# A two-layer decoder on one NeuronCore: the end of a layer in another order, the first slab by chunks, the mask on diagonal blocks

## The chip, the core and the metric

The kernel runs on one NeuronCore of a Trainium2 chip. TensorE multiplies matrices into PSUM (eight banks of 128 x 512 float32); VectorE (DVE), ScalarE (ACT) and GpSimd (POOL) do the elementwise work; SyncE (SP) issues most transfers. Each engine has its own stream of instructions, and they meet at semaphores. The metric is the device time of one execution in microseconds, the median of several runs.

## The reference

A trunk of two layers over 256 tokens of width 1024, in float32. All weights come from HBM; the experts are by far the most of them.

```python
def reference(x, ...):
    h = layer_norm(x, ln_in_g, ln_in_b)
    for l in range(DEPTH):
        mix = hybrid_mixer(h, w_in[l], w_out[l], ...)
        h = layer_norm(DEEPNORM_ALPHA * h + mix, ln_mix_g[l], ln_mix_b[l])
        ffn = grouped_moe(h, w_router, router_bias, w_gate[l], w_up[l], w_down[l])
        h = layer_norm(DEEPNORM_ALPHA * h + ffn, ln_ffn_g[l], ln_ffn_b[l])
    return h
```

`hybrid_mixer` projects h with w_in (1024 x 2560) and splits the columns: eight heads of causal attention with rotary q and k (one block of 256 keys, so plain causal attention here), a gated part with a causal 128 x 128 matrix, and a convolution part (sigmoid gate, 31 causal taps per channel, layer norm, SiLU). The three are joined and projected with w_out. `grouped_moe` gives each token two of 16 experts, each silu(h @ gate) * (h @ up) @ down with an inner width of 512.

## The kernel before

Tokens stand in two blocks of 128 rows (b = 0, 1). A ring of nine slots of 2 MB (`ring`) takes all large weights in the order of their use; SyncE issues a transfer into a slot as soon as TensorE has counted up `used` for it. Per layer there are five column slabs of w_in, two of w_out, and 48 units of expert weights (eight pairs of experts, six units each).

**Start of a layer.** The normalised rows (`normal`, signalled with `norm_ready`, one per block) are transposed by TensorE in `turn`: eight 128 x 128 transposes per block into two banks. `scaled_columns` brings them to `xT` with gain and shift, ScalarE the chunks 0 to 3 of each block, VectorE the chunks 4 to 7; each counts up its semaphore (`tr_act`, `tr_dve`) once per block. TensorE waits for both counts of block 1 in `wait_xT` (line 687) and then multiplies the first slab (lines 690 to 698), for which it needs all eight chunks of 128 channels in turn, for four groups of 128 columns. These are the two inputs of the convolution; ScalarE's sigmoid (line 972) waits for `used`, and VectorE's gate and 62 tap operations (lines 1418 to 1437) follow.

**Attention.** Scores are added in PSUM onto a causal mask that TensorE writes first, as a product of the identity and `mask_bf` in bf16. For the second block of queries (line 742) it writes both halves of the keys for two heads per bank, 512 columns, of which the first half of each head is zero.

**Experts.** Each pair of experts works on 128 slots: TensorE gathers tokens, multiplies gate and up, transposes, multiplies down (into banks 5 and 6), and `combine` spreads the result back to the 256 rows in four parts k (half n = k // 2 of the columns, block b = k % 2), each of two matmuls (`y_hi`, `y_lo`), in banks 7, 4, 7, 4. ScalarE makes `y_hi`, VectorE `y_lo` (line 1392). VectorE adds each part to `acc` (`add_back`, line 1355) and, after the last pair, takes statistics of it (`sum_stats`, line 1362); a bank is reused when `added` says so. Behind the eight pairs every engine compares the fullest expert's count with 64 (`If(n > SLOTS)`) and goes through further rounds only if it is larger; in this execution it is not, and TensorE, VectorE and ScalarE jump over them.

**End of a layer.** VectorE waits for its statistics, branches, aggregates them (`norm_variance`), GpSimd takes the inverse root (line 1060), and VectorE centres the rows (`norm_center`, line 1173), which is the next layer's `norm_ready`. In the last layer `norm_apply` (lines 1164 and 1167) writes each block's rows with gain and shift, and SyncE sends each block out as 512 KB.

**Keeping the clock.** `keep_clock(at, n)` issues n matmuls of ones (128 x 512, bf16) into a bank that nobody reads: 18 at the kernel's start, 6, 18 and 6 around the routing.

Of the kernel before, what the change touches and what calls it, by code (L numbers as in the profile page):

```python
# [8 lines left out]
ALU = mybir.AluOpType  # L9
# [54 lines left out]
KEEP_START, KEEP_MIX, KEEP_ROUTER, KEEP_SLOTS = 18, 6, 18, 6  # L64


TR_ACT, TR_DVE = 2 * TB, 2 * TB
# [31 lines left out]
def trunk(nc, x, ln_in_g, ln_in_b, w_in, w_out, sg_ln_g, sg_ln_b, sg_w, sg_b, conv_w, conv_b,  # L99
          conv_ln_g, conv_ln_b, ln_mix_g, ln_mix_b, w_router, router_bias, w_gate, w_up, w_down,  # L100
          ln_ffn_g, ln_ffn_b, table, out):
    with ExitStack() as ctx:
# [237 lines left out]
        def _(sp):  # L340
# [90 lines left out]
            for b in range(TB):  # L431
                sp.wait_ge(result_ready, b + 1)
                sp.dma_start(out[0, b * P:(b + 1) * P, :], h[:, b, :]).then_inc(out_done, 16)
            sp.wait_ge(out_done, 16 * TB)
# [3 lines left out]
        def _(pe):  # L438
# [41 lines left out]
            def wait_xT(l, stage, b):  # L480

                pe.wait_ge(tr_act, TR_ACT * l + TB * (stage // 2) + b + 1)
                pe.wait_ge(tr_dve, TR_DVE * l + TB * (stage // 2) + b + 1)
# [49 lines left out]
            def experts(l, ps, pairs, rnd, it):  # L533
# [108 lines left out]
                def combine(j, parts):  # L642
                    for k in parts:
# [5 lines left out]
                        if k >= 2:  # L649
                            nth("added", j, k - 1, 4)  # L650
                        elif j:
                            nth("added", j - 1, k + 3, 4)
                        for part in (y_hi, y_lo):
                            mm = pe.matmul(bank[(7, 4)[k % 2]][:, :], back[:, b, :], part[:, n * BANK:(n + 1) * BANK],  # L654
                                           start=part is y_hi, stop=part is y_lo)
# [23 lines left out]
            pe.wait_ge(pool_const, 3)  # L679
            keep_clock(5, KEEP_START)  # L680
            pe.wait_ge(table_in, 16)
            for l in range(DEPTH):
# [4 lines left out]
                wait_xT(l, 0, TB - 1)  # L687

                w = unit_at(u0).rearrange("p (c n) -> p c n", c=KC)
                for k in (2, 3, 0, 1):  # L690
# [4 lines left out]
                    for c in range(KC):  # L695
                        mm = pe.matmul(bank[4 + k // 2][:, (k % 2) * SEQ:(k % 2 + 1) * SEQ],  # L696
                                       w[:, c, k * P:(k + 1) * P], xT[:, c, :], start=c == 0, stop=c == KC - 1)
# [113 lines left out]
                for b in range(TB):  # L811
# [6 lines left out]
                    wait_xT(l, 2, b)  # L818
# [21 lines left out]
                main, more = passes[l]  # L840
                pe.wait_ge(n_hi_ready, TB * (l + 1))
                pe.wait_ge(n_lo_ready, TB * (l + 1))
                n = experts(l, main, PAIRS, 0, 0)
                with pe.If(n > SLOTS):
                    with pe.Fori(0, ROUNDS - 1) as rnd:
                        with pe.Fori(0, ITERS) as it:
                            experts(l, more, GROUP, rnd, it)
# [701 lines left out]
```

## Time and profile before

| what | value |
|---|---|
| median of the runs | 698.88 us (697.13 to 699.33) |
| the profiled execution | 698.79 us |
| its span, first to last instruction | 697.0 us |
| TensorE busy in matmuls | 659.8 us, 95% |
| VectorE, ScalarE, GpSimd busy | 319.6, 167.1, 71.4 us |
| mean granted TensorE clock | 0.98 |
| bytes moved | 240.74 MB, mean 345 GB/s |

TensorE is busy nearly all the time, and for long stretches the transfers run at over 400 GB/s as well. The share of busy time says little about a change at one place, so the chain of waits is read there, with the timeline of the engines that take part and the granted clock of short stretches. The clock is given as a share of 2.4 GHz; it has two levels, 1.0 and 0.5, and a stretch in between holds a change.

### The profile page before, as it was taken

What the parts mean: (1) busy time and instruction counts of PE and PEld (TensorE: products, weight loads), DVE (VectorE), ACT (ScalarE), POOL (GpSimd) and SP (SyncE); (2) the same over time, 40 slices, a digit from 0 to 9 for tenths busy, and PEclk for the clock granted to TensorE, in tenths of its full rate; (3) what the DMA queues carried; (4) which work ended last, traced back from release to release, by engine and by line L of the source; (5) the groups of instructions that cost most, each with busy time, mean ns of one, the idle gap of its engine ahead of it and who ended that gap; (6) DMA issues with size and microseconds to landing.
All of it is one profiled execution on the core that took longest, in us unless ns stands there. A gap on an engine that the chain in (4) does not pass through costs nothing.

```text
span 697.0 us, 7595 instructions
## 1 busy us (share of the span) xinstructions
PE 659.8 (95%) x3087; PEld 342.1 (49%) x3087; DVE 319.6 (46%) x613; ACT 167.1 (24%) x324; POOL 71.4 (10%) x67
## 2 busy tenths in 40 slices
PE   7999999999999999998689999989999999999982
PEld 4874587543333543332278656856333345333330
DVE  6898867610322220320687978773220330320326
ACT  3411763231110311110153128424101113101100
POOL 3403100510000000000060040006000000000001
PEclk9999999999999999999879999999999999999996
DMA  8999836099999999999999953334999999999991
GB/s 282 367 391 414 372 123 241 13 371 395 430 428 428 428 429 427 428 422 420 394 381 403 414 228 121 122 121 194 361 420 431 427 426 430 424 432 423 420 375 63
DMA packets 39438, 240.74 MB, mean 345 GB/s; under 512 B 4508, under 2 KB 8932, under 8 KB 24036
## 3 DMA queue, kind: packets, MB, share of 16 engines
q1 hardware_dynamic: 36612, 236.49, 83.7%
q10 hardware_dynamic: 2784, 3.67, 1.5%
q8 instruction: 28, 0.46, 0.3%
q14 instruction: 14, 0.11, 0.0%
HBM read 239.10 MB, written 1.05 MB: 345 GB/s over the span
## 4 chain that ended last, share of the span: by engine, by line
PE 73%; DVE 11%; DMA 10%; ACT 2%; issue 2%; SPq 1%; POOL 0%; DVEq 0%; POOLq 0%; ACTq 0%
PE bank L586 22%; PE bank L619 10%; DMA ring<-in_w_up 8%; PE bank L490 8%; PE bank L504 6%; PE bank L564 5%; PE bank L601 5%; PE bank L634 4%; PE bank L654 4%; DVE mix L1435 4%; PE bank L696 2%; DMA ring<-in_w_in 2%; DVE in_lo L1212 2%; PE bank L609 1%; PE bank L768 1%
## 5 line engine op out<-in xcount | busy, mean ns | idle before, releaser
L586 PE MATMUL bank<-ring,xe 128*64 128x512 f32 x768 | 167.6, 593 | 0.1
L1372 DVE TENSOR_TENSOR area_b<-area_b,bank 128x512 f32<-128x512 f32 x16 | 11.0, 688 | 231.4 <-PE bank L586 167.0
L586 PEld LDWEIGHTS bank<-ring,xe 128*64 128x64 f32 x768 | 55.2, 137 | 108.3 <-issue 107.7
L619 PE MATMUL bank<-ring,area_b 128*64 128x512 f32 x384 | 85.0, 596 | 0.0
L1392 DVE SCALAR_TENSOR_TENSOR y_lo<-bank,slot_gate,y_hi 128x512 fp32r<-128x512 f32 x32 | 24.0, 751 | 89.4 <-ACT y_hi L959 89.4
L1060 POOL TENSOR_TENSOR rstd<-var_eps,half_neg 128x1 f32<-128x1 f32 x18 | 11.8, 659 | 512.4 <-DVE var_eps L1159 512.3
L601 PE MATMUL bank<-ring,xe 128*64 128x512 f32 x256 | 57.0, 596 | 3.7 <-DMA ring<-in_w_up 2.6
L490 PE MATMUL bank<-ring,xT_area 128*128 128x512 f32 x128 | 55.9, 593 | 0.0
L619 PEld LDWEIGHTS bank<-ring,area_b 128*64 128x64 f32 x384 | 26.5, 137 | 50.0 <-issue 50.0
L1435 DVE SCALAR_TENSOR_TENSOR mix<-mix,tapsT 128x256 f32<-128x256 f32 x120 | 49.9, 486 | 0.0
L959 ACT ACTIVATE y_hi<-bank,slot_gate 128x512 fp32r<-128x512 f32 x32 | 22.0, 687 | 98.4 <-PE bank L619 70.7
L1355 DVE TENSOR_TENSOR h<-h,bank 128x512 f32<-128x512 f32 x64 | 40.8, 679 | 0.0
L504 PE MATMUL bank<-w_split,x_hi 128*128 128x512 f32 x128 | 39.7, 391 | 0.2
L949 ACT ACTIVATE area_b<-bank 128x256 f32<-128x256 f32 x16 | 6.1, 383 | 132.7 <-PE bank L572 132.7
L490 PEld LDWEIGHTS bank<-ring,xT_area 128*128 128x128 f32 x128 | 23.9, 191 | 27.7 <-issue 27.7
L601 PEld LDWEIGHTS bank<-ring,xe 128*64 128x64 f32 x256 | 17.7, 137 | 40.2 <-issue 33.0
L937 ACT ACTIVATE xe<-bank,col_par 128x512 f32<-128x512 f32 x32 | 24.9, 778 | 44.9 <-PE bank L564 44.9
L696 PE MATMUL bank<-xT_area,ring 128*128 128x256 f32 x128 | 31.5, 412 | 3.2 <-ACT xT_area L864 3.2
L946 ACT ACTIVATE area_b<-bank 128x512 f32<-128x512 f32 x16 | 9.6, 597 | 91.2 <-PE bank L586 67.5
L654 PE MATMUL bank<-y_hi,back 128*128 128x512 f32 x64 | 29.2, 456 | 2.3 <-DVE h L1355 2.3
L696 PEld LDWEIGHTS bank<-xT_area,ring 128*128 128x128 f32 x128 | 26.6, 209 | 7.9 <-ACT xT_area L864 3.7
L564 PE MATMUL bank<-pick,n_hi 128*128 128x512 f32 x64 | 29.9, 466 | 0.0
(171 smaller groups left out, 859.4 us busy)
## 6 DMA issues: line engine op xcount, KB each, us to landing
ring<-in_w_gate SPq DMA_DIRECT2D x32, 2048.0 KB, 20.0
ring<-in_w_up SPq DMA_DIRECT2D x32, 2048.0 KB, 19.6
ring<-in_w_down SPq DMA_DIRECT2D x32, 2048.0 KB, 21.0
ring<-in_w_in SPq DMA_DIRECT2D x9, 2048.0 KB, 18.1
ring<-in_w_out SPq DMA_DIRECT2D x4, 2048.0 KB, 21.0
ring<-in_w_in SPq DMA_DIRECT2D x2, 1024.0 KB, 7.7
h<-in_x SPq DMA_DIRECT2D x2, 512.0 KB, 4.1
ln_par<-in_ln_mix_g ACTq DMA_DIRECT2D x2, 512.0 KB, 14.7
```

The lines of the kernel that those rows point to most:

```text
L490: mm = pe.matmul(dst[:, :], xT[:, c, b * P:(b + 1) * P], w[:, c, :], start=c == 0, stop=c == KC - 1)
L504: mm = pe.matmul(bank[4 + 2 * b + n][:, :], x[:, k0, b * P:(b + 1) * P], w[:, part, :], start=k0 == 0 and k == 0, stop=k0 == KC - 1 and k ...
L564: mm = pe.matmul(bank[c % 2][:, :], part[:, b, c::KC], pick[:, b, :], start=b == 0 and part is n_hi, stop=b == TB - 1 and part is n_lo)
L586: mm = pe.matmul(bank[2 + m][e * SLOTS:(e + 1) * SLOTS, :], xe[:, k, at + e * SLOTS:at + (e + 1) * SLOTS], w[e][:, k * DE:(k + 1) * DE], s ...
L601: mm = pe.matmul(bank[2 + u % 2][e * SLOTS:(e + 1) * SLOTS, :], xe[:, k, at + e * SLOTS:at + (e + 1) * SLOTS], w[:, e, c, :], start=k == 0 ...
L619: mm = pe.matmul(bank[5 + n][e * SLOTS:(e + 1) * SLOTS, :], hidT[:, k, e * SLOTS:(e + 1) * SLOTS], w[e][:, k * D + n * BANK:k * D + (n + 1 ...
L634: mm = pe.matmul(bank[5 + n][e * SLOTS:(e + 1) * SLOTS, :], hidT[:, k, e * SLOTS:(e + 1) * SLOTS], w[:, e, c, n * BANK:(n + 1) * BANK], st ...
L654: mm = pe.matmul(bank[(7, 4)[k % 2]][:, :], back[:, b, :], part[:, n * BANK:(n + 1) * BANK], start=part is y_hi, stop=part is y_lo)
L696: mm = pe.matmul(bank[4 + k // 2][:, (k % 2) * SEQ:(k % 2 + 1) * SEQ], w[:, c, k * P:(k + 1) * P], xT[:, c, :], start=c == 0, stop=c == KC ...
L937: act.activation(xe[:, c, :], bank[c % 2][:, :], ACT.Identity, scale=col_par[:, 2 * l + 1, 0, c:c + 1], bias=col_par[:, 2 * l + 1, 1, c:c ...
L1355: dve.tensor_tensor(a, a, bank[(7, 4)[k % 2]][:, :], ALU.add).then_inc(s["added"], 1)
L1435: ins = dve.scalar_tensor_tensor(out=conv[:, cb, :], in0=src, scalar=tap, in1=conv[:, cb, :], op0=ALU.mult, op1=ALU.add)
```

## The change

On TensorE the body of a layer becomes a function, and `layers_from` puts the next layer inside the branch: where no further rounds are needed, the code goes straight on with 18 matmuls of ones into bank 5 and the next layer; otherwise a second copy of the next layer follows the rounds. The first slab waits for the eight chunks one by one, in the order 0, 4, 1, 5, 2, 6, 3, 7 (ScalarE's and VectorE's by turns), for the first of the four column groups; ScalarE and VectorE signal each chunk. The mask of the second query block is written for the second half of the keys alone. The last pair's combine uses banks 7, 4, 2, 3, and VectorE's adds and statistics for it stand in another order. The wait for the statistics moves behind VectorE's branch. In the last layer, block 1 is written and sent in two halves of its columns.

```diff
+KEEP_TURN = 18
+COMB_BANKS, LAST_COMB_BANKS = (7, 4, 7, 4), (7, 4, 2, 3)
...
@@ sync
+            sp.wait_ge(result_ready, 1)
+            sp.dma_start(out[0, 0:P, :], h[:, 0, :]).then_inc(out_done, 16)
+            for n in range(2):
+                half = slice(n * BANK, (n + 1) * BANK)
+                sp.wait_ge(result_ready, n + 2)
+                sp.dma_start(out[0, P:2 * P, half], h[:, 1, half]).then_inc(out_done, 16)
...
@@ tensor, combine
-                        if k >= 2:
+                        banks = LAST_COMB_BANKS if ps.main and j == pairs - 1 else COMB_BANKS
+                        if banks[k] == COMB_BANKS[k] and k >= 2:
                             nth("added", j, k - 1, 4)
-                        elif j:
+                        elif k < 2 and j:
                             nth("added", j - 1, k + 3, 4)
...
@@ tensor, first slab
-                wait_xT(l, 0, TB - 1)
...
-                    for c in range(KC):
+                    for n in range(KC):
+                        c = n // 2 + 4 * (n % 2)
+                        if k == 2:
+                            pe.wait_ge((tr_act, tr_dve)[n % 2], TR * l + 4 * (TB - 1) + n // 2 + 1)
...
@@ tensor, mask of the second query block
-                    pe.matmul(bank[i][:, :], ident_bf[:, :],
-                              mask_bf[:, :].unsqueeze(1).to_broadcast([P, 2, 2 * P]), start=True, stop=False,
+                    pe.matmul(bank[i][:, :].rearrange("p (h k) -> p h k", h=2)[:, :, P:2 * P], ident_bf[:, :],
+                              mask_bf[:, P:2 * P].unsqueeze(1).to_broadcast([P, 2, P]), start=True, stop=False,
...
@@ tensor, layers
+            def layers_from(l):
+
+                n = layer(l)
+                if l == DEPTH - 1:
+                    with pe.If(n > SLOTS):
+                        more_rounds(l)
+                    return
+                with pe.If(n <= SLOTS):
+                    keep_clock(5, KEEP_TURN)
+                    layers_from(l + 1)
+                with pe.Else():
+                    more_rounds(l)
+                    layers_from(l + 1)
...
@@ scalar, scaled_columns (vector alike)
-                    ins.then_inc(tr_act, 1)
+                                       bias=col_par[:, norm, 1, c:c + 1]).then_inc(tr_act, 1)
...
@@ vector, experts
+                        if ps.main and j == pairs - 1 and n == 0:
+                            add_back(j, (0,))
-                for parts in ((0, 1), (2, 3)):
-                    add_back(pairs - 1, parts)
-                    sum_stats(pairs - 1, parts)
-                dve.wait_ge(s["stats"], 4 * (rnd * ITERS + it + (l + 1 if ps.main else 1)))
+                if ps.main:
+                    add_back(pairs - 1, (1,))
+                    sum_stats(pairs - 1, (0,))
+                    add_back(pairs - 1, (2,))
+                    sum_stats(pairs - 1, (1, 2))
+                    add_back(pairs - 1, (3,))
+                    sum_stats(pairs - 1, (3,))
...
@@ vector, behind the branch
+                dve.wait_ge(main.s["stats"], 4 * (l + 1))
+                norm = [norm_variance(b, 2) for b in range(TB)]
...
+                    for n in range(2):
+                        half = slice(n * BANK, (n + 1) * BANK)
+                        dve.scalar_tensor_tensor(out=h[:, 1, half], in0=h[:, 1, half], scalar=rstd[:, norm[1]:norm[1] + 1],
+                                                 in1=ln_par[:, 1, half], op0=ALU.mult, op1=ALU.add).then_inc(result_ready, 1)
```

The order of the built programs at the two places that matter, TensorE and VectorE where layer 0 ends. TensorE before: the last two combine parts, the branch, and the body of the further rounds, which starts with gathers (`pick`, `n_hi`); layer 1's first transposes (`tab`, `mix`) stand 149 rows behind the branch.

```order
L654 MATMUL bank7<-y_hi_72,back_69 128x512
L654 MATMUL bank7<-y_lo_73,back_69 128x512
L654 MATMUL bank4<-y_hi_72,back_69 128x512
L654 MATMUL bank4<-y_lo_73,back_69 128x512
L844 COMPARE_AND_BRANCH
L845 UNCONDITIONAL_BRANCH
L846 UNCONDITIONAL_BRANCH
L846 ISA
L564 MATMUL bank0<-pick_68,n_hi_70 128x512
L564 MATMUL bank0<-pick_68,n_lo_71 128x512
```

TensorE after: the same parts in banks 2 and 3 (line numbers moved), the branch, the matmuls of ones, the transposes and the first slab.

```order
L660 MATMUL bank2<-y_hi_72,back_69 128x512
L660 MATMUL bank2<-y_lo_73,back_69 128x512
L660 MATMUL bank3<-y_hi_72,back_69 128x512
L660 MATMUL bank3<-y_lo_73,back_69 128x512
L863 COMPARE_AND_BRANCH
L465 MATMUL bank5<-ones_bf 128x512 x18
L473 MATMUL bank0<-tab,mix 128x128 x4
L473 MATMUL bank1<-tab,mix 128x128 x4
L473 MATMUL bank2<-tab,mix 128x128 x4
L473 MATMUL bank3<-tab,mix 128x128 x4
L707 MATMUL bank5<-xT_area,ring 128x256 x16
L707 MATMUL bank4<-xT_area,ring 128x256 x16
```

Nothing stands between the branch and layer 1 now but the 18 matmuls.

VectorE before, the last pair of layer 0, from the two y_lo to the branch; what each row waits for is in brackets.

```order
L1392 SCALAR_TENSOR_TENSOR y_lo_73<-bank5,slot_gate,y_hi_72 128x512 [waits moe_y_hi]
L1392 SCALAR_TENSOR_TENSOR y_lo_73<-bank6,slot_gate,y_hi_72 128x512 [waits moe_y_hi]
L1355 TENSOR_TENSOR h<-h,bank7 128x512 [waits moe_comb]
L1355 TENSOR_TENSOR h<-h,bank4 128x512 [waits moe_comb]
L1362 BN_STATS stats<-h 128x6 [waits moe_added] x2
L1355 TENSOR_TENSOR h<-h,bank7 128x512 [waits moe_comb]
L1355 TENSOR_TENSOR h<-h,bank4 128x512 [waits moe_comb]
L1362 BN_STATS stats<-h 128x6 [waits moe_added] x2
L1509 COMPARE_AND_BRANCH [waits moe_stats]
```

VectorE after, the same stretch.

```order
L1417 SCALAR_TENSOR_TENSOR y_lo_73<-bank5,slot_gate,y_hi_72 128x512 [waits moe_y_hi]
L1380 TENSOR_TENSOR h<-h,bank7 128x512 [waits moe_comb]
L1417 SCALAR_TENSOR_TENSOR y_lo_73<-bank6,slot_gate,y_hi_72 128x512 [waits moe_y_hi]
L1380 TENSOR_TENSOR h<-h,bank4 128x512 [waits moe_comb]
L1387 BN_STATS stats<-h 128x6 [waits moe_added]
L1380 TENSOR_TENSOR h<-h,bank2 128x512 [waits moe_comb]
L1387 BN_STATS stats<-h 128x6 [waits moe_added] x2
L1380 TENSOR_TENSOR h<-h,bank3 128x512 [waits moe_comb]
L1387 BN_STATS stats<-h 128x6 [waits moe_added]
L1544 COMPARE_AND_BRANCH
```

The add of part 0 moved between the two y_lo, the other adds and statistics take turns, and the branch no longer waits for the statistics.

## Rows read from the trace of the kernel before

**Rows 1.** The page, part 2: granted TensorE clock in tenths, 40 slices

```profile
PEclk9999999999999999999879999999999999999996
```

**Rows 2.** Chain of waits at layer 0's end: start us, duration us, what

```profile
341.07 0.75 DVE y_lo L1392
...
345.39 1.21 DVE stats L1362 x2
...
346.63 0.07 DVEq L1509
346.70 0.15 issue
...
347.91 0.82 DVE mix L1173
348.74 0.60 issue
349.34 2.84 PE bank L468 x12
...
354.52 15.76 PE bank L696 x64
```

**Rows 3.** Stretches: length, busy PE to POOL, granted clock, DMA share, GB/s

```profile
13.00:14.00 1.00, 1.00 (x4) 0.84 (x3) 0.60 (x1) 1.00 (x2) 0.04 (x1) 0.60 1.04 374
344.00:344.50 0.50, 0.00 (x0) 0.00 (x0) 0.50 (x2) 0.00 (x0) 0.00 (x0) 0.80 1.01 389
357.50:358.00 0.50, 0.50 (x2) 0.39 (x2) 0.50 (x1) 0.50 (x2) 0.50 (x1) 0.55 1.06 389
415.00:420.00 5.00, 4.99 (x46) 3.47 (x44) 1.49 (x4) 4.95 (x8) 0.00 (x0) 1.00 0.02 3
460.00:464.00 4.00, 2.98 (x44) 2.04 (x42) 3.82 (x5) 1.96 (x4) 0.20 (x1) 1.00 0.16 70
```

**Rows 4.** Timeline, layer 0's start: start us, us, engine, line, operation [idle <-releaser]

```profile
7.78 0.81 DVE L1173 TENSOR_SCALAR mix<-h,mv,rstd 128x1024 f32<-128x1024 f32 x1
8.74 2.33 PE L468 MATMUL bank<-tab,mix 128*128 128x128 f32 x16 [0.93 <-DVE mix L1173]
9.52 2.90 ACT L864 ACTIVATE xT_area<-bank,col_par 128x128 f32<-128x128 f32 x8 [7.45 <-PE bank L468]
9.98 2.64 DVE L1193 TENSOR_SCALAR xT_area<-bank,col_par 128x128 f32<-128x128 f32 x8
12.73 15.74 PE L696 MATMUL bank<-xT_area,ring 128*128 128x256 f32 x64 [1.66 <-ACT xT_area L864]
```

**Rows 5.** Timeline of TensorE, last pair of layer 0

```profile
326.62 3.65 PE L601 MATMUL bank<-ring,xe 128*64 128x512 f32 x16 [1.31 <-DMA ring<-in_w_up]
...
340.57 0.40 PE L654 MATMUL bank<-y_lo,back 128*128 128x512 f32 x1
```

**Rows 6.** The last statistics (line 1362), all eight: ns min/median/max

```profile
L1362 DVE BATCH_NORM_STATS2 stats<-h x8: 674/680/689, 342.9 to 686.9; 128x6 f32<-128x512 f32 x8
```

**Rows 7.** Chain of waits: sigmoid's table load, masks of layer 0, the kernel's end

```profile
27.46 1.28 ACT L972
...
77.11 0.97 PE bank L742 x4
...
687.63 0.06 DVEq L1509
687.68 0.52 issue
```

**Rows 8.** Timeline: clock matmuls at the start and before routing; mask's weight loads

```profile
1.22 6.59 PE L460 MATMUL bank<-ones_bf 128*128 128x512 bf16 x18 [1.22 <-POOL w_rt_gain L1065]
...
77.04 0.55 PEld L742 LDWEIGHTS bank<-mask_bf,ident_bf 128*128 128x128 bf16 x4
...
123.99 4.05 PE L460 MATMUL bank<-ones_bf 128*128 128x512 bf16 x18
```

**Rows 9.** The output's transfers (line 433)

```profile
DMA to landing us min/median/max: 2.6/2.6/2.6
```

More of the change, by code:

```diff
@@ L430, in _ @@
                     sp.wait_ge(more.used, MORE_RING + (ROUNDS - 1) * PAIRS * PAIR_UNITS)
[L431 to L434, printed above, removed]
+            sp.wait_ge(result_ready, 1)
[4 more added lines that the diff above has]
+                sp.dma_start(out[0, P:2 * P, half], h[:, 1, half]).then_inc(out_done, 16)
+            sp.wait_ge(out_done, 16 * 3)
         @block.tensor
@@ L677, in experts, with more_rounds, layer @@
                 return fullest_here
[L679 to L682, printed above, removed]
+            def more_rounds(l):
+                with pe.Fori(0, ROUNDS - 1) as rnd:
+                    with pe.Fori(0, ITERS) as it:
+                        experts(l, passes[l][1], GROUP, rnd, it)
+            def layer(l):
                 u0 = l * LAYER_UNITS
@@ L839, in _ @@
                 keep_clock(7, KEEP_SLOTS)
-                main, more = passes[l]
+                main = passes[l][0]
                 pe.wait_ge(n_hi_ready, TB * (l + 1))
                 pe.wait_ge(n_lo_ready, TB * (l + 1))
[L843 to L847, printed above, removed]
+                return experts(l, main, PAIRS, 0, 0)
+            def layers_from(l):
[10 more added lines that the diff above has]
+                    layers_from(l + 1)
+            pe.wait_ge(pool_const, 3)
+            keep_clock(5, KEEP_START)
+            pe.wait_ge(table_in, 16)
+            layers_from(0)
         @block.scalar
@@ L1353, in add_back @@
                         nth("comb", j, k + 1, 4)
+                        banks = LAST_COMB_BANKS if ps.main and j == pairs - 1 else COMB_BANKS
                         a = acc[:, b, n * BANK:(n + 1) * BANK]
-                        dve.tensor_tensor(a, a, bank[(7, 4)[k % 2]][:, :], ALU.add).then_inc(s["added"], 1)
+                        dve.tensor_tensor(a, a, bank[banks[k]][:, :], ALU.add).then_inc(s["added"], 1)
                 def sum_stats(j, parts):
@@ L1394, in experts @@
                                                  op0=ALU.mult, op1=ALU.subtract).then_inc(s["y_lo"], 1)
-                for parts in ((0, 1), (2, 3)):
-                    add_back(pairs - 1, parts)
-                    sum_stats(pairs - 1, parts)
-                dve.wait_ge(s["stats"], 4 * (rnd * ITERS + it + (l + 1 if ps.main else 1)))
+                        if ps.main and j == pairs - 1 and n == 0:
[7 more added lines that the diff above has]
+                    sum_stats(pairs - 1, (3,))
+                else:
+                    for parts in ((0, 1), (2, 3)):
+                        add_back(pairs - 1, parts)
+                        sum_stats(pairs - 1, parts)
+                    dve.wait_ge(s["stats"], 4 * (rnd * ITERS + it + 1))
                 return fullest_here
@@ L1515, in _ @@
                             experts(l, more, GROUP, rnd, it)
+                dve.wait_ge(main.s["stats"], 4 * (l + 1))
+                norm = [norm_variance(b, 2) for b in range(TB)]
                 if l < DEPTH - 1:
-                    norm = [norm_variance(b, 2) for b in range(TB)]
                     for b in range(TB):
```

40 lines of the change are left out of this document (20 added, 20 removed).

## The prediction, written before the changed kernel ran

> **What bounds the kernel now.** I read the page's slices first. The TensorE clock line [rows 1] is at or near full speed everywhere but around slices 20 and 21, about 345 to 360 us, where layer 0 hands over to layer 1. The chain of waits for that place [rows 2] is the main view: from the last pair's second y_lo it runs through VectorE alone (adds, statistics) to 346.60, through one reciprocal root on GpSimd to the centring, then into TensorE's transposes at 349.34, into the first slab's matmuls at 354.52, and out of them at 370.28 into ScalarE's sigmoid, which starts the convolution. So in this hand-over every microsecond is on the path. The reader should see three oddities in it: 0.15 us of "issue" behind VectorE's branch, 0.60 us of "issue" before the transposes although their input was there at 348.73, and a slab of 15.76 us.
>
> The granted clock explains the last. It fell inside 344.0 to 344.5, half a microsecond after TensorE's last combine, and came back inside 357.5 to 358.0 [rows 3]: 1.2 GHz instead of 2.4 for all transposes and for the slab's first 3.43 us. Layer 0's own start shows the same steps with transposes at full clock [rows 4].
>
> Whether time saved at the hand-over reaches the end depends on the expert phase that follows. There TensorE waits for weights little, 1.31 us at most, at the last pair [rows 5], and between 415 and 420 us the DMA share is 0.02 [rows 3]: the ring of weight slots is full and waits for TensorE. The weight stream therefore starts when TensorE frees slots, and an earlier mixer moves the whole phase with it.
>
> **The layer's end on VectorE.** Before, the last pair's nine operations run without a gap from 341.07 to 346.60 [rows 2]: y_lo, two adds, two statistics, two adds, two statistics. After it is the same nine in another order, so the sum stays. The first add now stands ahead of the second y_lo; queued behind it are that y_lo and, through it, TensorE's third combine. The first combine ends at 340.97 [rows 5], just before 341.07, so I take 0; if it came late, at most one add, 0.60 us, would be lost. The last statistics now follow their own add directly: an operation lasts 0.68 us but the next of a pair starts after 1.21/2 [rows 2, 6], so the dependence costs some 0.08 us. The two fresh banks free the third combine from waiting for the adds, which buys nothing, since VectorE is the one that is late.
>
> The wait for all statistics moves behind the branch, so the branch runs under the last statistics (0.68 us). It showed 0.07 + 0.15 us at layer 0 and 0.06 + 0.52 at the end [rows 2, 7]. Net: 0.22 - 0.08 = 0.14 us at the hand-over, about 0.5 at the end. The Trainium skill (Advanced Engine Details and Errata, Control Flow Timing) prices a compare-and-branch at about 0.108 us; by that figure the two would be worth some 0.6 us less, 692.7 in all. The rows show more, and they stand.
>
> **TensorE's common case in line, and 18 clock matmuls.** The order shows that the jump over the rounds is gone: behind the branch stand 18 matmuls of ones, then the transposes. Three effects. First, the 0.60 us before the transposes: at layer 0's start the same hand-off took 8.74 - 8.59 = 0.15 [rows 4], so 0.45 us; bounds 0 and 0.60. Second, the clock. Eighteen such matmuls at full clock take 4.05 us [rows 8], here from about 343.5 to 347.6. The centring is done at about 348.6, so they fill idle time and delay nothing; at half clock they would (rival below). With the clock up, transposes to slab take what layer 0 showed, 12.73 - 8.74 = 3.99 us, instead of 354.52 - 349.34 = 5.18: 1.19 us. Third, the slab's 3.43 us at half clock become half as long: 1.7 us.
>
> **First slab chunk by chunk.** Before, TensorE waits until both engines have written all four chunks of both blocks. Taken from layer 0 [rows 4]: ScalarE writes eight chunks in 2.90 us from 9.52, so the first of the second block is there at 9.52 + 5 x 0.363 = 11.33; VectorE's at 9.98 + 5 x 0.33 = 11.63. TensorE began at 12.73, 0.11 after the last write. It could begin at 11.44, and the next chunk (VectorE's) is there before that first product of some 0.44 us ends. Gain 1.29 us, bounds 0.9 and 1.5. In layer 0 itself I count it as nothing: the slab ended at 12.73 + 15.74 = 28.47 and the sigmoid still had to wait for the table load until 28.74 [rows 4, 7].
>
> Hand-over in sum: 0.14 + 0.45 + 1.19 + 1.7 + 1.29 = 4.8 us.
>
> **Mask on the diagonal.** Four matmuls of 512 columns take 0.97 us on the chain in each layer [rows 7]; with 256 columns they take half, but not less than their weight loads, 0.55/4 = 0.138 us each [rows 8]. 4 x (0.243 - 0.138) = 0.42 us, twice 0.84. The scores follow directly on TensorE, so it is on the path; bounds 0 (softmax set otherwise) and 0.97.
>
> **The last rows.** The second half of the output went out as 512 KB, 2.6 us from issue to landing [rows 9]. It now goes in two parts, and only 256 KB remain behind the last operation. At the 389 GB/s of [rows 3] 256 KB less are 0.67 us; I take 0.6, for one more instruction on VectorE. SyncE issues three transfers for two, with nothing else queued. Bounds 0 and 0.7.
>
> **Sum.** 4.8 + 0.84 + 0.5 + 0.6 = 6.7 us. The profiled execution took 698.79 (span 697.0 and 1.8 around it), next to the median of 698.88: 692.1.
>
> **Rivals.**
> *The clock falls all the same.* After the 18 matmuls TensorE idles about a microsecond, then transposes. At layer 0's start 18 such matmuls, an idle stretch and transposes were followed by a fall inside 13 to 14 us, when the slab had begun [rows 3, 8]. For it: the same sequence. Against it: the idle stretch between transposes and slab, 1.66 us there, is about 0.4 here with chunks; and between 460 and 464 us, where TensorE transposes and waits by turns, the clock stayed at 1.00 with TensorE busy 2.98 of 4.00 [rows 3]. The slab would lose its 1.7 us: 693.8; with the 1.19 of the transposes too, 695.0. The Trainium skill (TensorE: Matmul & The Clock Gate, Part 4) says that the full rate does not engage for transposes; by that rule this rival is the forecast. The stretch from 460 to 464 does not agree with it.
>
> *The weights set the expert phase.* If the stream of weights did not move with TensorE, the 1.31 us of waiting at the last pair would grow by all that is won before, and only the tail's 1.1 us stay: 697.7. Against it stands the DMA share of 0.02 before the phase [rows 3].
>
> *The clock matmuls come late (slower than before).* The trace does not say when TensorE was ready behind its branch, only that its next work began at 349.34. If the branch, also when it is not taken, holds TensorE until then, the 18 matmuls come after it, and at the kernel's start 18 of them took 6.59 us [rows 8]. Transposes then begin at 355.9, and the slab 3.99 - 1.29 = 2.7 later at 358.6, 4.1 after 354.52; its clock gives back 1.7, masks and tail 1.9: 0.5 slower, 699.3. It decides from a start of the 18 after about 348.8. Against it stand VectorE's branches of 0.22 and 0.58 us, both taken.
>
> *The change does less than it says.* If the chunks and the in-line path are worth only their lower bounds and the tail half its sum, 0.4 + 0.45 + 0.5 us are missing, and with half of the masks gone 693.9.
>
> **How the numbers follow.** Forecast 692.1 with 0.64 (its own range 690.5 to 693.3); clock lost 0.20; does less 0.07; weights 0.05; late matmuls 0.04. Everything more than 2.1 us (0.3%, about what a measurement of this kernel can tell from no change) below 698.9 counts as faster: the first three, 0.91. Same: weights and half of the late case, 0.07. Slower: its other half, where it is worse than priced, 0.02. Range: the upper bounds together give 691.4, and the runs of before lie up to 1.7 us under their median, so I open it at 690.3; it ends at 695.2, which takes in the lost clock. Left out are the weights, the late case and the edges of the rest.
>
> **What would show it.** Right: a granted clock of 1.00 from 344 to 360, the slab beginning about 2.7 us after the first transpose and lasting about 14 us, mask matmuls at 0.12 to 0.14 us, statistics to aggregate within 0.05 us, 3 us or less from the last operation to the end. Wrong: clock 0.50 in the slab (first rival); TensorE's wait for weights at the last pair grown by several us (second); the first matmul of ones later than 346 (third). A convolution that begins much later than the slab's end would mean that VectorE, not TensorE, sets it, and the hand-over's sum would fail.

## The result, and the profile after

The changed kernel took 692.38 us (median of 4 runs, 691.46 to 692.53), the kernel before 698.0 (4 runs, 696.72 to 699.33): a ratio of 0.9916, 95% interval 0.9898 to 0.9934. It is faster by 5.6 us. The profiled execution took 691.46, with a span of 689.6; it is the fastest of the four, the others took 692.37 to 692.53.

The page's clock line no longer dips at the hand-over [rows 1]; only its last slice, where the work ends, is low:

```profile
PEclk9999999999999999999999999999999999999997
```

Two stretches of [rows 3] agree: the granted clock was 0.80 and 0.55 in them before, and is now 1.00 in both. The columns are those of [rows 3]; the clock is the third number from the end.

```profile
344.00:344.50 0.50, 0.50 (x4) 0.26 (x3) 0.50 (x2) 0.00 (x0) 0.00 (x0) 1.00 1.05 389
357.50:358.00 0.50, 0.50 (x4) 0.43 (x3) 0.50 (x1) 0.50 (x1) 0.50 (x1) 1.00 1.11 376
```

The chain of waits through the hand-over (start, length, what; it answers to [rows 2]):

```profile
339.96 0.68 PE bank L660 x2
...
345.61 0.70 DVE stats L1387
346.32 0.02 issue
346.34 0.22 DVE mv L1183
...
346.82 0.56 POOL rstd L1085
347.38 0.03 issue
347.40 0.82 DVE mix L1198
348.23 0.04 issue
348.27 0.73 PE bank L473 x4
349.00 0.03 issue
349.02 1.87 ACT xT_area L890 x5
350.89 0.14 issue
351.02 14.07 PE bank L707 x64
365.09 0.02 issue
365.11 0.61 ACT area_a L997
```

And the same stretch on TensorE's timeline, where the 18 matmuls of ones stand (start, length, work, and in brackets the idle time ahead of it with what ended it):

```profile
342.87 0.39 PE L660 MATMUL bank<-y_lo,back 128*128 128x512 f32 x1
343.10 4.06 PE L465 MATMUL bank<-ones_bf 128*128 128x512 bf16 x18
348.27 2.06 PE L473 MATMUL bank<-tab,mix 128*128 128x128 f32 x16 [1.11 <-DVE mix L1198]
351.02 14.05 PE L707 MATMUL bank<-xT_area,ring 128*128 128x256 f32 x64 [0.70 <-ACT xT_area L890]
```

The reader should see four things. TensorE goes from its last combine to the matmuls of ones without a gap. Behind the centring (`mix`) 0.04 us of "issue" stand where [rows 2] had 0.60. From the first transpose to the slab it is now 2.75 us instead of 5.18. The slab takes 14.07 instead of 15.76. From the end of the last statistics to the sigmoid, the measure of the hand-over used below, before had 370.30 - 346.60 = 23.70 us; now it is 365.11 - 346.32 = 18.79.

### The profile page after: what moved, and what is told of

It reads as the page before. It is cut to its first block, busy times and chain, and to the rows that moved or that the text cites. A ratio compares the mean times of both kernels' runs of the same rounds, so it can differ in the third digit from the quotient of the medians.

```text
span 689.6 us, 7631 instructions
## 1 busy us (share of the span) xinstructions
PE 658.3 (95%) x3105; PEld 339.1 (49%) x3105; DVE 321.0 (47%) x614; ACT 166.7 (24%) x324; POOL 71.2 (10%) x67
## 4 chain that ended last, share of the span: by engine, by line
PE 73%; DVE 11%; DMA 10%; ACT 2%; SPq 1%; issue 1%; POOL 0%; DVEq 0%; POOLq 0%; ACTq 0%
PE bank L591 22%; PE bank L624 10%; DMA ring<-in_w_up 8%; PE bank L495 8%; PE bank L509 6%; PE bank L569 5%; PE bank L606 5%; PE bank L660 4%; PE bank L639 4%; DVE mix L1470 4%; PE bank L707 2%; DMA ring<-in_w_in 2%; DVE in_lo L1236 2%; PE bank L614 1%; PE bank L779 1%
## 5 line engine op out<-in xcount | busy, mean ns | idle before, releaser
L624 PE MATMUL bank<-ring,area_b 128*64 128x512 f32 x384 | 85.0, 595 | 0.0
L639 PE MATMUL bank<-ring,area_b 128*64 128x512 f32 x128 | 28.3, 595 | 1.6 <-DVE area_b L1403 1.6
L707 PE MATMUL bank<-xT_area,ring 128*128 128x256 f32 x128 | 28.1, 380 | 1.2 <-ACT xT_area L890 1.2
```

Source lines behind the costliest of these rows:

```text
L624: mm = pe.matmul(bank[5 + n][e * SLOTS:(e + 1) * SLOTS, :], hidT[:, k, e * SLOTS:(e + 1) * SLOTS], w[e][:, k * D + n * BANK:k * D + (n + 1 ...
L639: mm = pe.matmul(bank[5 + n][e * SLOTS:(e + 1) * SLOTS, :], hidT[:, k, e * SLOTS:(e + 1) * SLOTS], w[:, e, c, n * BANK:(n + 1) * BANK], st ...
```

## The experiments

All kernels were timed against the kernel before; "half clock" is the stretch around the hand-over in which the windows of the profiled execution show a granted clock of 0.50, its ends worked out from the half-microsecond windows in which it changed. Before took 697.75 us in the comparison of e1, e2, e3 and e8, 697.42 in that of e4 to e7, 698.23 in that of e9 to e11 and 698.57 in that of e12.

| kernel | median us | ratio to before (95%) | statistics to sigmoid | half clock |
|---|---|---|---|---|
| before | 698.0 | | 23.70 | 344.3 to 357.95 |
| changed | 692.38 | 0.9916 (0.9898-0.9934) | 18.79 | none |
| changed, branch jumps (e3_jump) | 698.3 | 1.0005 (0.9994-1.0015) | 25.00 | 347.1 to 353.9 |
| before + matmuls of ones (e8_before_clock_mm) | 702.49 | 1.0066 (1.0048-1.0083) | 27.12 | 348.4 to 355.2 |
| jump over short code (e11_near_jump) | 692.31 | 0.9917 (0.9901-0.9933) | 18.79 | none |
| no matmuls of ones (e1_no_clock_mm) | 693.92 | 0.9943 (0.9926-0.9959) | 20.38 | 347.6 to 354.4 |
| jump, no matmuls (e9_jump_no_mm) | 694.08 | 0.9941 (0.9925-0.9957) | 20.07 | 346.4 to 353.3 |
| whole slab waits (e2_whole_slab) | 694.64 | 0.9953 (0.9936-0.9970) | 19.98 | none |
| in line + matmuls alone (e10_line_and_mm_only) | 696.83 | 0.9980 (0.9967-0.9992) | 21.90 | 353.2 to 356.6 |
| chunks alone (e12_chunks_only) | 696.05 | 0.9972 (0.9957-0.9986) | 20.66 | 347.0 to 353.9 |

### TensorE's branch

**e3_jump**: the branch as before, with the matmuls of ones behind it.

```diff
-                with pe.If(n <= SLOTS):
-                    keep_clock(5, KEEP_TURN)
-                    layers_from(l + 1)
-                with pe.Else():
+                with pe.If(n > SLOTS):
                     more_rounds(l)
-                    layers_from(l + 1)
+                keep_clock(5, KEEP_TURN)
+                layers_from(l + 1)
```

> The changed kernel with TensorE's branch as before: it jumps over the further rounds, and the 18 clock matmuls and the next layer stand behind them. When the first clock matmul starts tells when TensorE is ready behind a taken branch. Theory (0.60 us of issue in the kernel before was the jump): ready within about 0.6 us, the 18 end before the centring, no more than 0.3 us lost, 692.4 to 692.7 us. Rival (the jump holds TensorE until about 347 to 349): the 18 start 3 to 6 us after the last combine, the clock has fallen, transposes begin 3 to 6 us later, 695 to 699 us.

Measured: 698.3, no faster than before. Its chain of waits:

```profile
344.15 5.15 issue
349.30 6.34 PE bank L465 x18
355.63 0.45 PE bank L473 x4
...
358.11 14.07 PE bank L707 x64
```

TensorE had nothing to wait for and yet began nothing for 5.15 us after its last combine; then the matmuls of ones ran into the time in which the transposes were due. The rival held: the whole gain goes when the jump comes back.

**e8_before_clock_mm**: the kernel before, with only the matmuls of ones added behind its branch.

```diff
                 with pe.If(n > SLOTS):
...
+                if l < DEPTH - 1:
+                    keep_clock(5, KEEP_TURN)
```

> The kernel before with nothing but 18 clock matmuls between the jump and layer 1's transposes. Theory: the clock stays at 1.00, transposes to slab 4.0 us instead of 5.18 and slab 14.1 instead of 15.76: 2.9 us less, about 695.1 us. Rival (the jump holds TensorE): the 18 start at about 347 to 349 at half clock and push the transposes to 352 or later: as the kernel before or slower, 698 to 701 us.

Measured: 702.49, slower than before by 0.66%. The chain shows the same hold, 5.62 us here, and the same late matmuls:

```profile
344.56 5.62 issue
350.18 6.53 PE bank L460 x18
356.71 0.45 PE bank L468 x4
```

**e9_jump_no_mm**: e3_jump without the matmuls of ones.

```diff
                     more_rounds(l)
-                keep_clock(5, KEEP_TURN)
                 layers_from(l + 1)
```

> The changed kernel with the branch of before on TensorE (it jumps over the further rounds) and without the 18 clock matmuls between the layers; the rest is as changed. With the run without clock matmuls (in line, 693.9), the run with the jump and the matmuls (698.3) and the changed kernel (692.4) it makes the table of both edits complete. Theory (the hold of about 5.2 us behind a taken branch starts at TensorE's last combine and nearly ends by itself before the transposes' data is there): the transposes begin about 0.5 us later than without the jump, at the same lower clock: 694.4 (693.9 to 695.2), that is, the jump costs 0.5 without the matmuls and 5.9 with them. Rival (the jump itself costs the 5 us wherever it stands, and the matmuls only their own time): about 698.

Measured: 694.08, inside the theory's range. The last combine ended at about 343.7 and the transposes began at 348.84, again 5.1 us of nothing:

```profile
348.84 3.68 PE L473 MATMUL bank<-tab,mix 128*128 128x128 f32 x16 [5.10 <-DVE mix L1195]
```

But now nearly all of it lies under VectorE's end of the layer: 0.14 us of "issue" is left in the chain, 0.04 in e1. So the jump costs 5.9 us with the matmuls (698.3 against 692.38) and nothing that these runs can tell without them (694.08 against 693.92, from two comparisons whose ratios to before are 0.9941 and 0.9943).

**e11_near_jump**: e3_jump with less to jump over.

```diff
                 with pe.If(n > SLOTS):
-                    more_rounds(l)
+                    keep_clock(5, 1)
                 keep_clock(5, KEEP_TURN)
```

> The run with the jump again (branch taken, then 18 clock matmuls and the next layer), but the code that the branch jumps over is one matmul and not the further rounds; these are left out on TensorE (they are not executed with these inputs). Theory (the hold belongs to a target far away in the code): the gap behind the last combine is far below 5 us, the matmuls begin before 346, the transposes are not late, 692.4 to 693.2. Rival (TensorE holds for about 5 us at any taken branch): the gap is again 5 us and the time 698.3.

Measured: 692.31, the changed kernel's time. TensorE's timeline, with the branch taken as in e3_jump:

```profile
343.47 0.40 PE L660 MATMUL bank<-y_lo,back 128*128 128x512 f32 x1
343.71 4.06 PE L465 MATMUL bank<-ones_bf 128*128 128x512 bf16 x18
348.86 2.05 PE L473 MATMUL bank<-tab,mix 128*128 128x128 f32 x16 [1.09 <-DVE mix L1196]
```

The hold is gone. So neither the comparison nor the taken branch by itself holds TensorE; what matters is the code that is jumped over. The edit took out its loops as well as its length, and no kernel tells the two apart. One row of the DMA queues goes with the hold. Between 346 and 347 us, inside it, e3_jump shows, as before and e9_jump_no_mm do, one packet of queue q8, which the profile's page calls "instruction":

```profile
q8 instruction: 1, 0.02, 6.8%
```

In e8 and e12 it stands between 347 and 348. In the changed kernel and the eight variants of it that go on in line or jump over one matmul no packet of q8 lies between 343 and 351. Windows of 0.01 us give its place: 346.75 in before, 346.70 in e3, 347.58 in e8, 346.24 in e9 and 347.28 in e12. TensorE's first instruction behind the hold follows 2.59 to 2.60 us later in all five, whether that is a matmul of ones, which waits for nothing, or a transpose. So in before, e9 and e12 too the transposes began when the hold ended, and not when VectorE was done.

The hold itself is the same length with either order of the last pair, if it is counted from the VectorE operation for which TensorE waits last ahead of the branch. That is the second add in the old order (its end is at 343.02 in before, 343.76 in e8, 343.50 in e12) and the second y_lo in the new (342.91 in e3, 342.48 in e9); TensorE's next instruction comes 6.3 to 6.4 us later in all five. Two matmuls of the combine still run behind this wait in the old order and four in the new, which is why the idle time is 5.5 to 5.6 us with the one and 5.1 with the other.

The Trainium skill (Runtime: NRT & Kernel Launch, Instruction fetch mechanics) says that a taken branch whose target is not in the fetched window forces a DMA fetch of the target page before execution can go on. The traces agree: the five kernels with the packet in this place are the five that jump over the rounds, and their TensorE stood for 5.1 to 5.6 us. How much code it takes was not measured.

### The matmuls of ones and the chunks

**e1_no_clock_mm**: the changed kernel without the matmuls of ones.

```diff
                 with pe.If(n <= SLOTS):
-                    keep_clock(5, KEEP_TURN)
                     layers_from(l + 1)
```

> The changed kernel without the 18 clock matmuls at the hand-over; all else as changed. Theory (the clock is a term of its own): the granted clock falls to 0.50 about 344 and stays there for one stretch into the slab, transposes to slab take about 3.9 us instead of 2.75 and the slab 15.7 instead of 14.07, in sum 2.9 us more, about 695.2 us. Rival (the chunks alone keep the clock up, by leaving less idle time): slab 14.1 us, within 0.5 us of the changed kernel.

Measured: 693.92, between the two. The clock does fall, and the 16 transposes take 3.68 us instead of 2.06. But the slab takes 14.72, not 15.76:

```profile
349.18 3.68 PE bank L473 x16
352.85 14.72 PE bank L707 x64
```

**e2_whole_slab**: the slab waits until all chunks are written.

```diff
+                pe.wait_ge(tr_act, TR * l + TURNED)
+                pe.wait_ge(tr_dve, TR * l + TURNED)
                 w = unit_at(u0).rearrange("p (c n) -> p c n", c=KC)
```

> The changed kernel, but TensorE waits for all chunks before the first slab. Theory: transposes to slab 4.0 us instead of 2.75, slab unchanged at 14.07 with the clock at 1.00: 1.25 us more, about 693.6 us. Rival (the longer idle time lets the clock fall as in layer 0 of the kernel before): slab 15.7 us as well, 2.9 us more, about 695.3 us. In layer 0 the slab may begin 1.3 us later and be slower without any effect on the sigmoid, which waits for its table load.

Measured: 694.64, 1.0 above the theory's 693.6. In the profiled execution (693.42) the hand-over is longer by the theory's 1.2 and the slab runs at full clock. The other six runs spread up to 695.63: those at 694.6 or more show a mean clock of 0.989 to 0.991, the shorter ones 0.993 or 0.994. That pointed to a clock that falls in some executions; the next kernel caught one.

**e10_line_and_mm_only**: e2_whole_slab with the edits of e4 to e7, whose diffs stand below, in one kernel: of the change only the in-line path and the matmuls of ones are left (each chunk is still counted, but TensorE waits for all).

> The changed kernel with everything put back but two edits, TensorE's common case in line and the 18 clock matmuls: whole slab waits, full mask, the wait for the statistics ahead of VectorE's branch, the old order and banks of the last pair, and the last block written out whole. Theory (the terms as the trace of the changed kernel shows them add up): against before it gains the 0.56 of the missing issue gap, about 1.2 in the transposes and evictions and 1.7 in the slab, 3.4 in all, so 694.2 (693.6 to 694.8). Rival (the medians of the single undoings add up: 2.2 for the whole slab, 1.0 for the mask, 0.8 for the wait, 0.5 for the output): 696.9, a gain of about 1.

Measured: 696.83; the rival's number. The windows of its trace say why. The slab began at 352.73 after TensorE had idled for 1.88 us, and the clock fell after it had begun:

```profile
350.50:352.50 2.00, 0.34 (x4) 0.15 (x2) 2.00 (x7) 2.00 (x7) 1.92 (x2) 1.00 1.05 382
352.50:356.50 4.00, 3.77 (x10) 3.10 (x11) 3.21 (x3) 4.00 (x7) 4.00 (x2) 0.59 1.05 388
356.50:360.00 3.50, 3.50 (x17) 3.06 (x17) 3.50 (x2) 2.74 (x4) 3.42 (x3) 0.99 1.07 366
```

The slab took 15.75 us. The hand-over of 21.90 is e2's 19.98 plus 1.68 for this slab and 0.23 for VectorE's branch, which e10 has put back. Layer 0's start before showed the same: 1.66 us idle, then a fall inside 13 to 14 [rows 3, 4]. The gap does not always bring the fall: of the seven places in the traces where the slab followed a gap of 1.65 to 1.89 us at full clock (layer 0 of before, both layers of e2, e8 and e10) the clock fell in these two. With chunks the gap is 0.45 to 0.70, and in 17 such places it fell in none; layer 0 of the changed kernel:

```profile
11.40 14.05 PE L707 MATMUL bank<-xT_area,ring 128*128 128x256 f32 x64 [0.46 <-ACT xT_area L890]
```

**e12_chunks_only**: e9_jump_no_mm with the edits of e4 to e7: of the change only the slab begun chunk by chunk is left.

> The kernel before with one edit alone, the slab begun chunk by chunk with a semaphore step for each chunk; TensorE's branch jumps as before, there are no clock matmuls, and mask, end of the layer, wait for the statistics and output are as before. Theory (TensorE has no gap between the transposes and the slab, the granted clock is back at full rate by about 353.5 instead of 357.75, so that the slab takes about 14.5 instead of 15.76, besides the 1.3 by which it begins earlier): hand-over shorter by 2.5 to 3.4, so 694.6 to 695.5. Rival (the clock stays low for as long as before; only the 1.3 is gained, and what the run without matmuls and with the jump won beyond that, 694.1, came from the mask, the end and the output): 696.5 to 697.

Measured: 696.05, between the two expectations, so the median leaves it open (1.0 to 3.0 us by the interval). In the profiled execution the hand-over is 3.04 us shorter than in that of before, and the clock was back by 353.9.

```profile
349.23 0.65 issue
349.88 3.68 PE bank L471 x16
353.56 14.17 PE bank L705 x64
```

```profile
347.00:353.50 6.50, 3.62 (x17) 3.46 (x18) 3.71 (x11) 2.26 (x7) 4.67 (x4) 0.50 1.06 389
354.00:360.00 6.00, 6.00 (x30) 5.25 (x29) 5.74 (x6) 5.98 (x11) 5.92 (x3) 1.00 1.06 383
```

Before, TensorE was at half clock for 13.65 us, with 1.51 us without work between transposes and slab; with chunks, in e1, e9 and e12, for 6.8 us. So with chunks the slab begins earlier, and in these executions the clock also came back earlier. That the missing gap is the reason is argued from these four traces; no kernel changed the gap alone at half clock, and only one execution of before was profiled, one with a low mean clock (0.980). The runs speak against giving the chunks all of it. The eight runs of e12 with a mean clock of 0.987 or more have a median of 695.89, the six such runs of before in the same comparison one of 696.91: 1.0 us, about the 1.3 by which the slab begins earlier. The rest of the 2.5 between the medians is that a lower mean clock shows in 4 of 12 runs with chunks and in 11 of 17 without; whether the chunks make it rarer is not shown.

### The smaller parts

The ratios to before of e4 to e7 are 0.9939, 0.9936, 0.9925 and 0.9934, each with an interval of 0.0015 to 0.0017 to either side, that is about 1.1 us. Differences of 0.5 to 1.0 us from the changed kernel's median, which comes from another comparison, are therefore no proof alone; what each part is worth is read from the traces.

**e4_full_mask**: the mask over both halves of the keys, as before.

```diff
-                    pe.matmul(bank[i][:, :].rearrange("p (h k) -> p h k", h=2)[:, :, P:2 * P], ident_bf[:, :],
-                              mask_bf[:, P:2 * P].unsqueeze(1).to_broadcast([P, 2, P]), start=True, stop=False,
+                    pe.matmul(bank[i][:, :], ident_bf[:, :],
+                              mask_bf[:, :].unsqueeze(1).to_broadcast([P, 2, 2 * P]), start=True, stop=False,
```

> The changed kernel with the mask written over all 512 columns again. Theory: each layer's four mask matmuls take 0.97 us on the chain instead of 0.54, all that follows is 0.43 us later per layer: 0.86 us more, about 693.2 us. Rival (softmax or the weight stream sets the pace): later work at the same times, within 0.2 us of the changed kernel.

Measured: 693.41, 1.0 more than the changed kernel. The chain at layer 0 of the changed kernel, then of e4_full_mask:

```profile
77.07 0.54 PE bank L753 x4
```

```profile
77.22 0.97 PE bank L753 x4
```

**e5_wait_before_branch**: VectorE waits for its statistics ahead of the branch.

```diff
                 n = experts(l, main, PAIRS, 0, 0)
+                dve.wait_ge(main.s["stats"], 4 * (l + 1))
                 with dve.If(n > SLOTS):
```

> The changed kernel with VectorE's wait for the statistics in front of the branch again. Theory (the branch was hidden by the last statistics): from their end to the aggregate 0.25 us instead of 0.04 at layer 0 and 0.6 instead of 0.04 at the end: 0.8 us more, about 693.1 us. Rival (the branch was cheap and the order of the operations brought the gain): under 0.2 us more.

Measured: 693.15, 0.77 more. The branch is back on the chain of waits, with 0.07 and 0.15 us at the hand-over and, at the kernel's end:

```profile
682.64 0.06 DVEq L1545
682.70 0.52 issue
683.22 0.22 DVE mv L1183
```

where the changed kernel has:

```profile
680.56 0.70 DVE stats L1387
681.26 0.02 issue
681.28 0.22 DVE mv L1183
```

**e6_old_order**: the last pair's adds and statistics in pairs and in banks 7 and 4, as before.

```diff
-COMB_BANKS, LAST_COMB_BANKS = (7, 4, 7, 4), (7, 4, 2, 3)
+COMB_BANKS, LAST_COMB_BANKS = (7, 4, 7, 4), (7, 4, 7, 4)
...
-                if ps.main:
-                    add_back(pairs - 1, (1,))
-                    sum_stats(pairs - 1, (0,))
...
+                for parts in ((0, 1), (2, 3)):
+                    add_back(pairs - 1, parts)
+                    sum_stats(pairs - 1, parts)
```

> The changed kernel with the old order of the last pair's adds and statistics and the old two banks; the wait stays behind the branch. Theory (the new order brings nothing, since VectorE's sum is the same and the last pair of operations now depends on each other): from the end of the last down product to the aggregate as long as before or up to 0.1 us shorter: 692.2 to 692.5 us. Rival (the banks and the earlier first add matter): 0.3 to 0.7 us longer at both layers' ends.

Measured: 692.21. From the end of the last down product to the aggregate e6 has 6.30 us, the changed kernel 6.38. The order and the two fresh banks are worth nothing that can be measured.

**e7_whole_output**: the last block normalised (`norm_apply`) and written out whole.

```diff
-            for n in range(2):
-                half = slice(n * BANK, (n + 1) * BANK)
-                sp.wait_ge(result_ready, n + 2)
-                sp.dma_start(out[0, P:2 * P, half], h[:, 1, half]).then_inc(out_done, 16)
+            sp.wait_ge(result_ready, 2)
+            sp.dma_start(out[0, P:2 * P, :], h[:, 1, :]).then_inc(out_done, 16)
...
```

> The changed kernel with the second block of rows written and sent as one piece of 512 KB. Theory: from the last operation's end to the span's end 3.1 us instead of 2.46, and that operation ends 0.13 us earlier: 0.5 us more, about 692.9 us. Rival (the time after the last operation is fixed): no difference above 0.15 us.

Measured: 692.85, 0.47 more. From the last operation's end to the end of the span e7 has 3.06 us, the changed kernel 2.46. In the latter the two halves (256 KB each) land 2.0 us after their issue, the whole block before 2.6 [rows 9], and the last two operations begin at 685.73 and take 1.41 us together:

```profile
out<-h SPq DMA_DIRECT2D x1, 512.0 KB, 2.6
out<-h SPq DMA_DIRECT2D x2, 256.0 KB, 2.0
```

## Why the prediction was right, and where its reasons were not

The forecast of 692.1 stands 0.3 us from the measured 692.38, and the steps of its sum, read in the two profiled executions, agree one by one. Four runs of the changed kernel differ by 1.1 us, so the mechanism is to be judged by the steps; that the time came out to 0.3 us is in part luck.

| step | predicted | in the traces | undone alone, median |
|---|---|---|---|
| VectorE's end of the layer | 0.14 | 0.17 | |
| "issue" ahead of the transposes | 0.45 | 0.56 | e9 against e1: 0.2, within the noise |
| transposes to slab: full clock 1.19, chunks 1.29 | 2.48 | 2.43 | e1 1.5, e2 2.3 |
| the slab at full clock | 1.7 | 1.69 | (with e1, e2) |
| hand-over in sum | 4.8 | 4.85 | |
| mask, two layers | 0.84 | 0.86 | e4 1.0 |
| branch at the kernel's end | 0.5 | 0.52 | e5 0.77, with the hand-over's branch |
| output in halves | 0.6 | 0.48 | e7 0.5 |
| sum | 6.7 | 6.7 | |

The column of the traces takes the hand-over from the last pair's first combine, 0.34 us earlier after than before. The tail's 0.48 is made of 0.61 less from the last operation to the end of the span (3.07 to 2.46), less 0.13 for the second instruction.

**That the gain reaches the end** was the second step, and it held. The expert phase moved with the mixer: the wait for weights at the second layer's last up-projection is 1.32 us, as long as the 1.31 of [rows 5]. After, second layer, last pair:

```profile
656.26 3.65 PE L606 MATMUL bank<-ring,xe 128*64 128x512 f32 x16 [0.19 <-DMA ring<-in_w_gate]
661.23 3.65 PE L606 MATMUL bank<-ring,xe 128*64 128x512 f32 x16 [1.32 <-DMA ring<-in_w_up]
```

The wait ahead of it, for the gate weights, is 0.19 us here, and 0.16 to 0.81 in the traces of the experiments. In the profiled execution of before it was 0.62. These 0.43 us are most of what the two profiled executions differ by (7.33 us) beyond the 6.7; the rest was not traced.

**Layer 0's start** gave nothing, as counted. Its slab began 1.33 us earlier and ended 3.0 us earlier, but the sigmoid, behind its table load, began at 28.72 (28.76 before).

**The mask's price was right, its reason was not.** The prediction let 256 columns take 0.138 us each because of their weight loads, 0.55 us for four [rows 8]. That row runs from the first load to the end of the last, with pauses; one load takes 0.098 us, in the changed kernel as in before:

```profile
L753 PEld LDWEIGHTS bank<-mask_bf,ident_bf x8: 96/98/99, 77.0 to 412.9; 128*128 128x128 bf16 x8
```

The four matmuls still took 0.54 us on the chain, 0.135 each and not the 0.12 of half the columns. What sets the 0.135 is not shown.

**The sum belongs to one kind of execution.** The profiled execution of before had a mean clock of 0.980. Of the 63 timed runs of before, the 21 at 0.980 to 0.983 had a median of 699.05 and the 29 at 0.987 or more one of 697.08; the 13 in between had 698.90. The mean clock covers the whole execution, so it is only a rough sign of what happened at the hand-over. The median gain, 5.6, mixes the groups; against the first alone it is 6.7. Two microseconds of the gain are thus a loss that before had in some executions only. The prediction took the 3.43 us at half clock in the slab as a fixed cost. It set the sum against the execution that it came from, which makes the time right; the gain that it states holds for such executions only.

**Who earns what was mis-told.** The prediction gave 1.19 + 1.7 us to the matmuls of ones and 1.29 to the chunks. The two are not separate terms. With chunks and no matmuls (e1, e9) the hand-over is 20.1 to 20.4 us, within 1.3 to 1.6 of the changed kernel; the half clock lasts 6.8 us there, and lasted 13.65 in the profiled execution of before. With matmuls and no chunks (e2, e10) there is a gap of 1.9 us ahead of the slab, and the clock fell behind it in the trace of e10 and not in that of e2. Alone, by the medians, the chunks are worth more than priced, 2.5 us (e12) for 1.29, and the in-line path with its matmuls less, 1.4 (e10), which by the terms should have been 3.4. Both medians mix executions. Among runs of like mean clock the chunks bring 1.0 us. The four runs of e10 at 0.992 or more have a median of 695.94, 3.1 less than the 699.05 of before's low group, which is nearly the terms' 3.4; the eight others, with 697.35, take 1.4 more, near the 1.68 that the slab lost in the profiled one. The prediction's first rival, a clock that falls all the same, had named this gap as the thing to look at, and said that chunks make it short. That argument held, and the rival's own time (693.8 to 695.0) is what e1 and e2 show, each with one of the two taken away.

By the page that the prediction cited with that rival (the Trainium skill, TensorE: Matmul & The Clock Gate, Part 4: the full rate does not engage for transposes) the transposes should not have run at the full rate; the trace shows 1.00 through all of them, at 2.06 us for the 16, and 3.68 at half clock in e1.

**The step that failed is the branch.** The prediction counted the in-line path at 0.45 us, the gap that the chain showed. It saw the other possibility as a rival (late matmuls, 699.3), but tied it to a branch that holds TensorE "also when it is not taken", and argued against it with VectorE's branches of 0.22 and 0.58 us. The runs show that TensorE was held for 5.5 us in before as well: its last combine ended at 343.81 and its next work began at 349.34, under VectorE's end of the layer, with 0.60 showing. Before, on TensorE's timeline:

```profile
349.34 3.68 PE L468 MATMUL bank<-tab,mix 128*128 128x128 f32 x16 [5.53 <-DVE mix L1173]
```

The timeline puts this wait down to the centring, but the same 2.6 us lie between the q8 packet and the transposes as in the kernels whose matmuls of ones wait for nothing. The in-line path is therefore worth 0.6 us or less by itself and is the condition for what the matmuls of ones bring: with the jump, the matmuls of ones come at 349.3, as the rival said (it had the transposes at 355.9; e3 has 355.63), and the time is 698.3. The sum was right because the changed code falls through. The chain of [rows 2] showed only the hold's last 0.60 us; the rest looked like a wait for VectorE.

**What stays open.** How long the jumped-over code must be for the hold, and whether its loops matter. That the packet on the instruction queue is what TensorE waits for is argued from its place in the traces, the same 2.6 us ahead of the next instruction in all five, and not shown by an experiment of its own. Where before loses its 2 us in some executions is not shown, and how much of the earlier return of the clock is due to the chunks is open. No version was measurably faster than the changed kernel; further rounds placed elsewhere, so that a jump stays short, were not tried.

## What to carry to other kernels

An idle engine in front of a late input may be held by something else whose end the input hides; before putting new work into such a gap, find out when the engine is really free. Code that nearly always runs should follow in line, or the skipped code should be short: here the skipped rounds held TensorE for 5 us. And where a clock falls, look for the gaps ahead of and behind the work that suffers: beginning the slab by chunks, which closes the gap of 1.5 us ahead of it, gave 2.5 us alone (1.0 to 3.0 by its interval), and the in-line path with 18 matmuls in the idle time 1.4 (0.6 to 2.3), so that neither is shown to be worth more. Where a kernel's executions fall into groups by their clock, compare like with like before giving a term its price.

## What was not expected of the hardware

TensorE stood for 5.1 to 5.6 us behind a jump over the further rounds, in five kernels (before, e3, e8, e9, e12), each time until 2.6 us after one packet of the q8 instruction queue, and for nothing measurable behind a jump over one matmul. VectorE's branches took 0.22 and 0.58 us [rows 2, 7]. The moment at which the granted clock fell was not a fixed time after the work stopped: with the last combine ended between 343.7 and 344.6 us, it was 344.3 in before, 346.4 in e9, 347.0 in e12, 347.6 in e1 and 348.4 in e8. And the half clock at the hand-over lasted 3.4 us in e10, 6.8 in e1, e3, e8, e9 and e12, and 13.65 in before. Within one kernel, the 12 runs of e10 lie between 695.37 and 697.96, with mean clocks of 0.988 to 0.994: what one execution loses to the clock is not what the next one does.
